# Prologue rebuilt: gates from the raw input in fp32, the keys' unit first, squares in their own buffer

### Which function is being tuned?

```python
def decoder_layer(x, st, ..., lead, chunk):          # x: (B, T, 2048), fp32, one layer
    u = rmsnorm(x, norm_pre_mix)                     # x * rsqrt(mean(x*x) + 1e-6) * w
    mo, new_st = mixer(u, st, w_in, ...)
    x = x + rmsnorm(mo, norm_post_mix)
    u = rmsnorm(x, norm_pre_ffn)
    g, up = split(u @ w_gate_up)                     # 2048 -> 2 x 5632
    x = x + rmsnorm((silu(g) * up) @ w_down, norm_post_ffn)

def mixer(u, st, w_in, ...):                         # 8 mLSTM heads and 8 gated DeltaNet heads of 128
    proj = u @ w_in
    mq, mk, mv, mo, mi, mf, gq, gk, gv, gz, ga, gb = split(proj)      # mi mf ga gb: 8 columns each, the gates
    li, lf = mi + b_i, log_sigmoid(mf + b_f)
    hm = rmsnorm(mlstm(mq, mk, mv, li, lf), m_norm) * sigmoid(mo)
    cq, ck, cv = silu(causal_conv(gq, gk, gv))
    lg, beta = -exp(A_log) * softplus(ga + dt_bias), sigmoid(gb)
    og = rmsnorm(delta_rule(l2norm(cq), l2norm(ck), cv, lg, beta), g_norm) * silu(gz)
    return concat(hm, og) @ w_out
```

### What was edited?

The gates' weights are multiplied by the norm weights once and used in fp32 on `x_t`, even and odd k tiles in two column groups of the array; a small matmul with `spread_rows` adds the two and puts each type of gate at its place. The squares go to `x_sq`, which lies over the last three weight slots, so that unit 10 is fetched only once they are used; eight matmuls sum them instead of four, with one addition on VectorE fewer for each quarter. Head 0's order is GK T0 GV T1 T2 T3 MK MV, the first half of GK's unit is fetched ahead of the last quarter of x, and its splitting stands between the quarters'. Filling matmuls (`keep_busy`) are put where TensorE waits at the start. Own-token input, two rows of the gate chain, and `colg` move to GpSimd, other copies to ScalarE.

```diff
+FIRST_ORDER = (GK, T0, GV, T1, T2, T3, MK, MV)
 DONE = [2, 10, 12, 14, 16, 24, 32, 40]
 TQ_AT = 18
-ROWS_AT = 31
-COLS_AT = 34
+FIRST_TQ_AT = 26
+SQUARES_AT = 6
+ROWS_AT = 33
+COLS_AT = 37
...
+    return [(kind, at) for kind in (FIRST_ORDER if h == 0 else range(8)) for at in range(2 if kind in T_UNITS else 8)]
...
+        x_sq = sb("x_sq", [P, KT, TU], F32, sq_w)
...
-        wg_hi, wg_lo = sb("wg_hi", [P, KT, GATE_ROWS], F32R, x_ctx), sb("wg_lo", [P, KT, GATE_ROWS], F32R, x_ctx)
+        spread_r = sb("spread_r", [GATE_SUMS, GATE_ROWS], F32, x_ctx)
+        warm = sb("warm", [P, 512], F32, x_ctx)
...
+                if q == 3:
+                    (a, b), at = parts_of(0)[0], RAW_AT[0]
+                    sp.dma_start(raw[at][:, a:b], A["w_in"][0][:, a:b]).then_inc(arrival(0, 0)[0], 16)
...
+                if u == RAW_SLOTS - SQ_SLOTS:
+
+                    need(sp, (a_pe, 0, "ss"))
...
-            pool.memset(wg_hi[:, :, :].bitcast(F32), 0.0)
-            pool.memset(wg_lo[:, :, :].bitcast(F32), 0.0).then_inc(*a_pool.step("wgz"))
+            pool.memset(warm[:, :], 1.0 / P).then_inc(*a_pool.step("warm"))
             pool.memset(eps_c[:, 0:1], EPS)
             pool.memset(eps_c[:, 1:2], 1.0).then_inc(*a_pool.step("eps"))
-            need(pool, (a_pe, 0, "ss"))
+            pool.wait_ge(norms_in, 16)
+            for q in range(4):
+
+                pool.wait_ge(x_in[q], 16)
+                pool.tensor_tensor(four(u_own, q), four(x_t, q)[:, :, TU - HQ:TU], norms[:, 4 * q:4 * q + 4].unsqueeze(2).to_broadcast([P, 4, HQ]),
+                                   ALU.mult).then_inc(*a_pool.step(f"uo{q}"))
+
+            need(pool, (a_pe, 0, "ss"), (a_pool, 0, "uo3"))
...
+            need(pool, (a_dve, 0, "gsc"), (a_pool, 0, "zcol"), (n_pool, 0, "pad"))
+            pool.tensor_scalar(src_of(2)[:, 0:T], g_row[:, :], -1.0, None, ALU.mult).then_inc(*a_pool.step("ngg"))
+            for x, z in ((0, P), (P, 2 * P), (2 * P, T - DEC), (T - DEC, T)):
+                ins = pool.tensor_scalar(src_of(5)[:, x:z], g_row[:, x:z], -1.0, g_row[:, z - 1:z], ALU.mult, ALU.add)
+            ins.then_inc(*a_pool.step("kh"))
+            need(pool, (a_dve, 0, "gbr"), (a_act, 0, "iexp"))
...
-                if q == 0:
-                    act.wait_ge(gates_in, 16)
-                    need(act, (a_pool, 0, "wgz"))
-                    for n in range(4):
-                        ins = act.activation(wg_hi[:, :, QUAD * n:QUAD * n + H], wg_raw[:, :, H * n:H * n + H], ACT.Copy)
-                    ins.then_inc(*a_act.step("wgh"))
-            for q in range(4):
-                a(f"sq{q}", four(x_t, q), four(x_t, q), ACT.Square, (a_dve, 0, f"xn{q}"), dep=False)
-            for half in range(2):
-                split_hi(act, GK, half)
+                if q < 2:
+                    a(f"sq{q}", four(x_sq, q), four(x_t, q), ACT.Square, dep=False)
+                else:
+                    split_hi(act, unit(0, GK), q - 2)
+            for q in (2, 3):
+                a(f"sq{q}", four(x_sq, q), four(x_t, q), ACT.Square, dep=False)
+            a("sums", gates[0:GATE_SUMS, :], psum[0:GATE_SUMS, 7, 0:TU], ACT.Copy, (a_pe, 0, "sums"), dep=False)
 
             need(act, (a_pool, 0, "eps"))
             a("ln", r_all[:, :], psum[:, 3, 0:TU], ACT.Ln, (a_pe, 0, "ss"), scale=1.0 / KT, bias=eps)
             a("r", r_all[:, :], r_all[:, :], ACT.Exp, scale=-0.5)
+            for half in range(2):
+                split_hi(act, unit(0, GV), half)
...
+            a("gown", rows_b[:, B_G:B_EG], g_row[:, OWN0:T], ACT.Copy, dep=False)
+            a("egi", rows_b[:, B_EG:B_E], beta[:, 1, OWN0:T], ACT.Copy)
+            need(act, (a_pool, 0, "zcol"))
+            a("bc", src_of(4)[:, 0:T], beta[:, 0, :], ACT.Copy, dep=False)
+            first_tap(0, "k")
+            a("iexp", rows_b[:, B_IN:B_W], rows_b[:, B_IN:B_W], ACT.Exp, (a_dve, 0, "it"), dep=False)
             a("em", src_of(6)[:, OWN0:T], m_row[:, OWN0:T], ACT.Exp, (a_dve, 0, "msc"), scale=-1.0)
             for half in range(2):
-                split_hi(act, MK, half)
+                split_hi(act, unit(0, MK), half)
+            own_rows(0)
             a("wl", src_of(1)[:, 0:T], src_of(1)[:, 0:T], ACT.Exp, (a_dve, 0, "wls"))
-            a("kh", src_of(5)[:, 0:T], src_of(5)[:, 0:T], ACT.Exp, (a_dve, 0, "kh3"))
+            a("kh", src_of(5)[:, 0:T], src_of(5)[:, 0:T], ACT.Exp, (a_pool, 0, "kh"))
+            for half in range(2):
+                split_hi(act, unit(0, MV), half)
             own_columns(0)
             first_tap(0, "q")
-            first_tap(0, "k")
-            for half in range(2):
-                split_hi(act, MV, half)
...
             def squares(q):
-                need(pe, (a_dve, 0, f"ae{q}"))
-                return mm(psum[:, 3, 0:TU], mean, x_t[:, 4 * q, :], q == 0, q == 3)
+                need(pe, (a_dve, 0, f"ad{q}"))
+                for k in (4 * q, 4 * q + 1):
+                    ins = mm(psum[:, 3, 0:TU], warm[:, 0:P], x_sq[:, k, :], k == 0, k == 13)
+                return ins
...
+            def keep_busy(n):
+
+                mm(psum[:, 5, 0:n], warm[:, 0:P], warm[:, 0:n])
+
+            need(pe, (a_pool, 0, "warm"))
+            for _ in range(3):
+                keep_busy(512)
+            need(pe, (a_dve, 0, "wgn"))
             for k in range(KT):
                 if k % 4 == 0:
-                    need(pe, (a_dve, 0, f"xn{k // 4}"))
-                ins = all_tokens(psum[0:GATE_ROWS, 7, 0:TU], wg_hi[:, k, :], wg_lo[:, k, :], k, k == 0, k == KT - 1)
-            ins.then_inc(*a_pe.step("gates"))
-            for part in range(DONE[T0]):
+                    if k == 4:
+                        keep_busy(256)
+                    elif k:
+                        squares(k // 4 - 2)
+                    pe.wait_ge(x_in[k // 4], 16)
+                rows = slice(LO * (k % 2), LO * (k % 2) + 4 * H)
+                ins = mm(psum[rows, 7, 0:TU], wg_raw[:, k, :], x_t[:, k, :], k < 2, k >= KT - 2)
+            ins.then_inc(*a_pe.step("sums"))
+            for _ in range(3):
+                keep_busy(256)
+            for part in range(8):
+                if part == SQUARES_AT:
+                    squares(2)
+                    squares(3).then_inc(*a_pe.step("ss"))
+                    pe.wait_ge(spread_in, 16)
+                    need(pe, (a_act, 0, "sums"))
+                    mm(psum[0:GATE_ROWS, 4, 0:TU], spread_r[:, :], gates[0:GATE_SUMS, :]).then_inc(*a_pe.step("gates"))
                 unit_part(0, part)
-            pe.wait_ge(const_in, 16)
-            for q in range(4):
-                ins = squares(q)
-            ins.then_inc(*a_pe.step("ss"))
...
-            for part in range(DONE[T0], DONE[MV]):
-                if part == TQ_AT:
+            for part in range(8, DONE[MV]):
+                if part == FIRST_TQ_AT:
...
+            def add_pairs(q):
+
+                need(dve, (a_act, 0, f"sq{q}"))
+                a(f"ad{q}", tt, x_sq[:, 4 * q:4 * q + 2, :], x_sq[:, 4 * q:4 * q + 2, :], x_sq[:, 4 * q + 2:4 * q + 4, :], ALU.add, dep=False)
+
+            a("wgn", tt, wg_raw[:, :, :], wg_raw[:, :, :], norms[:, 0:KT].unsqueeze(2).to_broadcast([P, KT, 4 * H]), ALU.mult, dep=False)
             for q in range(4):
-                dve.wait_ge(x_in[q], 16)
-                a(f"uo{q}", tt, four(u_own, q), four(x_t, q)[:, :, TU - HQ:TU], norms[:, 4 * q:4 * q + 4].unsqueeze(2).to_broadcast([P, 4, HQ]),
-                  ALU.mult, dep=False)
                 need(dve, (a_act, 0, f"uh{q}"))
                 for k in range(4 * q, 4 * q + 4):
                     ins = stt(u_hl[:, k, 1, :], x_t[:, k, :], norms[:, k:k + 1], u_hl[:, k, 0, :].bitcast(F32), ALU.mult, ALU.subtract)
                 ins.then_inc(*a_dve.step(f"xn{q}"))
-                if q == 0:
-                    need(dve, (a_act, 0, "wgh"))
-                    for n in range(4):
-                        at = slice(QUAD * n, QUAD * n + H)
-                        ins = tt(wg_lo[:, :, at], wg_raw[:, :, H * n:H * n + H], wg_hi[:, :, at].bitcast(F32), ALU.subtract)
-                    ins.then_inc(*a_dve.step("wgl"))
-            for q in range(4):
-                need(dve, (a_act, 0, f"sq{q}"))
-                a(f"ad{q}", tt, x_t[:, 4 * q:4 * q + 2, :], x_t[:, 4 * q:4 * q + 2, :], x_t[:, 4 * q + 2:4 * q + 4, :], ALU.add, dep=False)
-                a(f"ae{q}", tt, x_t[:, 4 * q, :], x_t[:, 4 * q, :], x_t[:, 4 * q + 1, :], ALU.add)
+                if q < 2:
+                    add_pairs(q)
+                else:
+                    split_lo(dve, unit(0, GK), q - 2)
+            for q in (2, 3):
+                add_pairs(q)
+            dve.wait_ge(small_in, 16 * SMALL)
+
+            need(dve, (a_pe, 0, "gates"), (a_act, 0, "r"))
+            a("gates", tt, gates[:, :], psum[0:GATE_ROWS, 4, 0:TU], r_all[0:GATE_ROWS, :], ALU.mult, dep=False)
+            a("gb", ts, gates[:, :], gates[:, :], bias_q[:, 0:1], None, ALU.add)
             for half in range(2):
```

(142 more changed lines are left out.)

11 lines of the change are left out of this document (3 added, 8 removed).

### What does the profiler show before the change?

One profiled execution on the slowest core, in us unless ns is written; L12 is line 12 of the kernel. 1 busy time (PEld: TensorE's weight loads), 2 busy tenths in 40 slices (PEclk: granted clock), 3 DMA queues, 4 the chain that ended last, 5 costly groups with the idle time before them and its releaser, 6 DMA issues.

```text
span 839.4 us, 11406 instructions; the slowest of 8 cores (833.0 to 839.4 us)
## 1 busy us (share of the span) xinstructions
PE 714.6 (85%) x4472; PEld 434.0 (52%) x4472; DVE 282.6 (34%) x723; ACT 222.5 (27%) x570; POOL 43.6 (5%) x121
## 2 busy tenths in 40 slices
PE   5899999999999999999989899776766666666576
PEld 4697988879797987879354233111211111111123
DVE  6855564746566574645242200000000000000002
ACT  6543444625444452543222110000000000000001
POOL 1120110202010020200100000000000000000000
PEclk9999999999999999999999899999999999999997
DMA  9999966563846656493999999999999999999993
GB/s 279 341 301 346 315 194 224 148 228 117 256 141 175 211 169 206 118 287 121 295 311 334 340 337 331 343 345 344 337 337 344 345 342 330 347 347 343 329 344 137
DMA packets 34522, 231.70 MB, mean 276 GB/s; under 512 B 4653, under 2 KB 5045, under 8 KB 7333
## 3 DMA queue, kind: packets, MB, share of 16 engines
q1 hardware_dynamic: 33013, 227.29, 80.0%
q0 software_dynamic: 1312, 3.65, 3.4%
q10 hardware_dynamic: 144, 0.04, 0.0%
HBM read 228.47 MB, written 2.49 MB: 275 GB/s over the span
## 4 chain that ended last, share of the span: by engine, by line
PE 55%; DMA 38%; ACT 3%; DVE 2%; SPq 1%; issue 1%; ACTq 0%; DVEq 0%
PE psum L842 32%; DMA raw<-in_w_gate_up 24%; DMA raw<-in_w_down 12%; PE psum L846 8%; PE psum L848 7%; PE psum L847 7%; DMA raw<-in_w_in 3%; ACT sg L618 1%; ACT whi L438 1%; SPq L509 1%; SPq L516 0%; PE psum L966 0%; PE psum L1070 0%; PE psum L1058 0%; DVE wlo L444 0%
## 5 line engine op out<-in xcount | busy, mean ns | idle before, releaser
L842 PE MATMUL psum<-raw,u 128*36 128x512 f32 x672 | 158.4, 603 | 64.2 <-DMA raw<-in_w_gate_up 60.9
L846 PE MATMUL psum<-u_hl,whi 128*128 128x276 f32 x512 | 162.5, 317 | 3.0 <-DVE wlo L444 3.0
L848 PE MATMUL psum<-u_hl,wlo 128*128 128x276 f32 x512 | 149.4, 292 | 0.0
L847 PE MATMUL psum<-u_hl,whi 128*128 128x276 f32 x512 | 149.0, 291 | 0.0
L842 PEld LDWEIGHTS psum<-raw,u 128*36 128x36 f32 x672 | 35.8, 113 | 183.6 <-DMA raw<-in_w_gate_up 111.6
L842 PE MATMUL psum<-raw,fh 128*36 128x512 f32 x336 | 80.7, 607 | 29.9 <-DMA raw<-in_w_down 29.9
L846 PEld LDWEIGHTS psum<-u_hl,whi 128*128 128x128 f32 x512 | 98.1, 192 | 12.0 <-issue 6.8
L847 PEld LDWEIGHTS psum<-u_hl,whi 128*128 128x128 f32 x512 | 97.9, 191 | 0.0
L848 PEld LDWEIGHTS psum<-u_hl,wlo 128*128 128x128 f32 x512 | 97.5, 190 | 0.0
L1188 DVE TENSOR_SCALAR gu_rows<-psum,r_ffn 36x512 f32<-36x512 f32 x11 | 8.3, 756 | 237.1 <-PE psum L842 237.1
L444 DVE TENSOR_TENSOR wlo<-raw,whi 128x1024 fp32r<-128x1024 f32 x64 | 79.8, 1254 | 6.5 <-ACT whi L438 6.5
(11 more groups left out here) (253 smaller groups left out, 740.3 us busy)
## 6 DMA issues: line engine op xcount, KB each, us to landing
raw<-in_w_gate_up SPq DMA_DIRECT2D x84, 1024.0 KB, 32.7
raw<-in_w_in SPq DMA_DIRECT2D x64, 1024.0 KB, 8.9
raw<-in_w_down SPq DMA_DIRECT2D x41, 1024.0 KB, 33.3
raw<-in_w_out SPq DMA_DIRECT2D x16, 1024.0 KB, 7.7
raw_states<-in_w_gate_up SPq DMA_DIRECT2D x4, 1024.0 KB, 32.5
x_t<-in_x_t SPq DMA_DIRECT2D x4, 552.0 KB, 8.4
raw_states<-in_w_down SPq DMA_DIRECT2D x2, 1024.0 KB, 35.0
bcast<-gate_rows POOLq DMA_DIRECT2D x7, 202.5 KB, 6.6
```

Of the source, the lines that this page charges most:

```text
L842: return pe.matmul(out, a, b, start=start, stop=stop, skip_group_check=True)
L846: pe.matmul(out, w_high, u_hl[:, k, 0, :], start=start, stop=False)
L847: pe.matmul(out, w_high, u_hl[:, k, 1, :], start=False, stop=False)
L848: return pe.matmul(out, w_low, u_hl[:, k, 0, :], start=False, stop=stop)
```

### How long did it take before?

| | before |
|---|---|
| time, median of 3 | 838.8 us (838.8 to 840.14) |
| the profiled execution | 841.23 us; span of its slowest core 839.4 us |
| TensorE busy | 714.6 us (85%) |
| VectorE, ScalarE busy | 282.6 us (34%), 222.5 us (27%) |
| chain that ended last | TensorE 55%, DMA 38%, ScalarE 3%, VectorE 2% |
| TensorE idle behind w_gate_up, w_down in the FFN | 64.2 us, 29.9 us |
| TensorE idle in the first 80 us | 9.7 us on the gates' low half, 3.0 us on `wlo`, 0.3 us on `u_hl` |
| mean granted clock, 0 to 30, 30 to 40, 40 to 60, 60 to 80 us | 1.00, 0.92, 0.87, 1.00 |

### Faster or slower?

About level: a run takes 0.29% more time than it did.

The changed kernel takes 841.62 us (median of 20 runs), the kernel before 839.69 us (20 runs). The ratio is 1.0029, 95% interval 1.002 to 1.0038: slower by 0.2 to 0.4%, against a forecast of 832 us. On another chip, where everything takes some 7 us more, the ratio was 1.0028 (1.0009 to 1.0048). The medians and ratios of all runs leave out executions in which the cores of one die ran slower at a lower clock.

What follows compares the result with a forecast made beforehand. TensorE was taken to bound the kernel from 120 us to the last head, then the FFN's weight stream. Head 0 ending near 54.5 us instead of 61.94 gave 838.8 - 7 = 831.8 us; predicted 832 us, range 828 to 836.5.

Steps and rivals of the forecast that it cites:

- What TensorE saves in the prologue should arrive whole at the end: From 120 us to the last head TensorE limits, then the FFN's weight stream, so prologue savings should reach the end whole.
- GV at 28, 9 us earlier: Prologue: the values' unit of head 0 was to start at 28 us, 9 us earlier than 36.94.
- the 2.6 us of lost clock: Before, from 40 to 60 us: mean granted clock 0.87 after TensorE's wait for GV, some 2.6 us lost.
- The kernel's last head-0 unit at 61.94 us as the point of departure: End of head 0: its last unit, taken at 61.94 us before, was to end near 54.5 us.
- the 7 that were promised: Whole kernel: 7 us taken from 838.8 us, from head 0 ending near 54.5 us instead of 61.94.
- The keys' unit at about 17 us: Start: splitting of x decides; head 0's keys' unit was to begin at about 17 us, 6.5 us earlier.
- Gates in about 4 us, squares at 4.2 us: Start: sixteen fp32 gate matmuls in pairs, about 4 us under x's arrival; eight squares matmuls, 4.2 us, half inside the unit.
- About two us given back to the longer chain on VectorE: Head 0: the three other T units and MK wait for VectorE's longer chain, giving back about 2 us.
- The other side: Head 0's recurrence waits for columns from a later gate chain; filling matmuls and lower clock give 842 us; slower 0.04.

### Why was the prediction wrong?

**The main cause.** The kernel was forecast to be 7 us faster and is 1.9 us slower, because near 67 us this kernel is held by the weight stream as much as by TensorE. The values' unit of head 1 (unit 13 of the stream) is split on ScalarE and VectorE in the middle of head 0's recurrence; until it has landed, the recurrence's work queued behind the split on VectorE, and then TensorE, stand still. The change made TensorE 1.5 us earlier at the end of head 0 (57.6 us for 59.1) and this landing 1.8 us later (67.3 us for 65.5). TensorE idled 3.0 us instead of 0.4 between 60 and 90 us, and on four of eight cores its granted clock fell afterwards, on two of them to a mean of 0.66 from 70 to 80 us. Two units behind head 0 the change was 2.1 us behind. Half of the idle time, 1.5 us, is the wait for unit 13; the other half is a second cause, told below. Fetching the 1 MB of states after unit 15 instead of ahead of unit 11, and nothing else, brought the changed kernel from a ratio of 1.0028 (to the kernel before on the same chip) to 0.9985, where the same move gave the kernel before only 0.14%. Delaying the stream of the kernel before with a useless copy, with no engine given work, made it 0.83% slower, with the same kind of idle time (5.9 us) and the same fall of the clock.

**"What TensorE saves in the prologue should arrive whole at the end": the step that failed.** It was drawn from the stretch after 120 us, where TensorE is busy 79.77 of 80 us and the DMA share is 0.57. That holds there: the 2.1 us that the change was behind at 74 us were carried on, as 2.5 us, to the last head. But between the prologue and that stretch the DMA engines are full, on the slowest core to 100 us (a share of 0.99 from 90 to 100 us, 0.78 from 100 to 110), and there the lead of 1.5 us was lost. The profile of before pointed to it: the first five slices of its DMA row (to 105 us) are all nines, and ScalarE waited 4.73 us (core 1) for unit 13. The Trainium skill, DMA: Bandwidth & Descriptors, section Where 436 GB/s comes from, puts HBM's limit at about 358 GB/s per core; the stretches here agree, with 337 to 353 GB/s at a share of 1.00. That TensorE hardly waited there was no slack in the stream: three of eight cores already waited 0.3 to 0.6 us for `tinv`.

**"GV at 28, 9 us earlier": a second step that failed, a reordering counted as a lead.** The values' unit of head 0 (GV) began at 29.38 us instead of 36.94. But before, three T units (queries and output gates) stood ahead of it, and now they stand behind it, and they take 5.35 us either way. Core 7 of the kernel before:

```profile
29.84 5.35 PE L842 MATMUL psum<-raw,u_own 128*39 128x512 f32 x24
```

The same row of the changed kernel starts at 35.67 us. So 5.35 of the 9 us were no lead. With them, and with the 2.6 us of lost clock given back, the prediction's own terms put the end of head 0 at 61.94 - 9 + 5.35 - 2.6 + 2 = 57.7 us and not at 54.5. The eight cores' mean was 57.6; that this agrees so well is luck, as the keys' unit was 1.8 us late and only 0.5 of the 2 us were given back.

**The kernel's last head-0 unit at 61.94 us as the point of departure.** That is the one core (of eight) on which the clock was low between 40 and 60 us (0.87; the others 1.00). The eight cores' mean is 59.1 us. So 2.8 us of the 7 that were promised were never there to gain on the others; the slowest core of one profiled run was taken for the kernel.

**The keys' unit at about 17 us.** It began at 18.83 us on core 1. The prediction missed what fetching the first half of the keys' unit early does to x: the last quarter of x landed at 16.4 us in the mean instead of 13.6. Keys' unit, T0 (the first T unit) and squares together were done at 29.4 to 29.5 us on core 1 in both kernels; all that the start gains is the order behind them: after the first six units TensorE stands at 41.0 us instead of 43.5. Of these 2.5 us, 0.98 go again into a transpose that moved behind that point, and 0.46 into a wait.

**Gates in about 4 us, squares at 4.2 us.** The gates took four times 1.12 us. The squares took 1.20 us for each of the first two quarters and 2.02 us for the last two, 4.4 us in all. Both terms held, to 0.5 us.

**About two us given back to the longer chain on VectorE.** The wait ahead of the next split unit (MK) was 0.46 us. A larger one, 1.6 us on every core, came at head 1's keys' unit; it is the second cause of the outcome. With the two small matmuls of the gate chain back at parts 31 and 34 of head 0's 40 it fell to 0.7 us in the mean, and the ratio went from 0.9985 to 0.996, both with the states' load moved. On core 1 ScalarE idles 4.80 us until the first of them in the changed kernel, 4.18 us in the kernel before and 3.27 us with the two put back, and the silu, and VectorE's work behind it, wait for that.

**The other side.** The prediction named, as the way to 842 us, a recurrence of head 0 that waits for its gate columns. The time was near, the mechanism was not: VectorE had copied the columns at 55.9 us, ahead of the last unit's end at 57.3, and what the recurrence waited for was a weight unit of the next head. Nearest to it comes the second cause, the later broadcast of the gate rows.

**What stays open.** Why the landing is later is settled only in part. Unit 9 was already 2.1 us late (48.5 us for 46.4), and from there to unit 13 no more time passed than before (18.8 us for 19.1). So the wait of unit 10 for the squares is not the cause; what is late is late before it. With the keys' unit fetched whole, unit 9 landed 1.2 us earlier on the same chip. For the rest, the extra load of `spread_rows` and the small loads' new place were not tried one by one. By 60 us the changed kernel had moved 17.74 MB per core and the one before 18.12. How far GpSimd's work beside two VectorE steps of the recurrence (`dec` and `dec_own`) costs the 0.7 us of idle time that stayed was not isolated either. The Trainium skill, GPSIMD Engine Reference, section 1. Specifications, says that GpSimd shares its SBUF interfaces with VectorE and contends with instructions that have two SBUF inputs; `dec` is one, and its 1.25 us for 0.80 beside GpSimd's work goes that way, but no run here moves that work alone.

### What carries over to other kernels?

A lead of an engine is worth what the next full resource lets through: between the place of a change and the stretch where the engine is the limit, look for slices with full DMA engines, and find the first transfer there that an in-order queue waits for. Count what of the stream lies ahead of that transfer and can come later; here one reordered 1 MB load was worth 0.43% to the changed kernel, more than the whole rebuilt prologue, which even with the load and the two matmuls in their better places is 0.26% ahead of the old one with the same load moved (across two chips). Before an earlier start of one piece of work is counted as a lead, subtract the work that was only moved behind it. And take milestones from all cores, not from the slowest one of a single profiled run.

### What did the runs show of the hardware?

- VectorE and ScalarE take their work in order, so a split waiting for data holds work that has its data. The Trainium skill, TensorE: Matmul & The Clock Gate, section Architectural detail: the array is 16× 32×32, not 1× 128×128, calls both strict FIFO; the traces agree, with 6.8 us of TensorE's waiting for `tinv` behind a split whose unit landed late, in the kernel before with its stream delayed.
- Idle time can cost twice. On one core of the changed kernel (on the third chip that was used), with 6.5 us of idle from 60 to 90 us, the granted clock fell to a mean of 0.57 from 70 to 80 us; two cores of the first chip idled 2.6 and 3.3 us without it, and one of the third 3.5 us. After 1.6 us, with the states' load moved, it stayed at 1.00 from 60 to 100 us on all eight cores.
- A copy of 512 KB from HBM to HBM on the weight queue delayed the units behind it by 5.5 us: from the landing of unit 9 to that of unit 13 it took 24.6 us for 19.1 (across two chips). The load of the states, 1,028 KB into SBUF at about the same place, costs less: with it moved behind unit 13 the same stretch took 16.4 us for 19.1 in the kernel before (across two chips), and 15.8 us for 19.1 in the changed kernel (on one chip, the two small matmuls moved besides).
